# Norms of the delta rule: row sums in column groups and a row-group broadcast on TensorE

## The diff under test

The sums of squares are laid out in rows in place of columns. Four products of 32 columns of ones with two blocks of squares (512 columns) each write 32 equal rows of one bank, one group of 32 partitions for each pair of blocks, so that the whole bank is filled. They run together, after six half chunks of the projection, in place of four sets of eight products between them. The root is taken over the whole bank, 128 x 512, into the first two blocks of `nsq`; the reciprocal covers 128 x 512 and the scaling of the queries 64 x 512, both after the last convolution in place of ahead of it. The broadcast is four products, each with 32 rows of a broadcast column of the identity as weights and 32 rows of the norms as data.

```diff
--- before.py
+++ after.py
@@ -292,6 +292,7 @@
         m3 = Carve(arena)
         Y2 = m3.take(NT, D)
         nsq = Carve(arena, m3.at).take(8, T)
+        qk_rows = nsq[:, 0:2, :].rearrange("p b t -> p (b t)")
         cvin = Carve(arena, m3.at + KD * T).take(12, CONV - 1 + T)
         gA, gTT = m3.take(8, P), m3.take(8, P)
         gT_, gTTb, gATb, gAT21, gM, gMT, gW = (m3.take(8, HALF) for _ in range(7))
@@ -328,7 +329,6 @@
         egc = m3.take(8)
         rz = m3.take(NT, MH)
         mx = m3.take(2, 2, 2)
-        qk_norm = m3.take(NT * 8)
         ms2 = m3.take(8)
         assert m3.at <= ARENA - N_ROUTE
         over_masks = masks.rearrange("p w s n -> p (w s n)")
@@ -1104,7 +1104,7 @@
             in2_evac()
 
             act.wait_ge(lnorm_sum, 1)
-            nc.scalar.activation(qk_norm, bank[1][:, 0:NT * 8], ACT.Sqrt, bias=epsc).then_inc(lnorm_root, 1)
+            nc.scalar.activation(qk_rows, bank[1][:, :], ACT.Sqrt, bias=epsc).then_inc(lnorm_root, 1)
             conv_out(4)
             conv_out(5)
             in2_evac()
@@ -1793,11 +1793,11 @@
             convolve(4)
             link(v.tensor_tensor(gD, gD, bc(beta, 2, P), ALU.mult))
 
+            convolve(5)
             dve.wait_ge(lnorm_root, 1)
-            link(v.reciprocal(qk_norm, qk_norm))
-            qn = qk_norm.rearrange("p (t b) -> p t b", t=NT)[:, :, 0:4]
+            link(v.reciprocal(qk_rows, qk_rows))
+            qn = qk_rows[0:HALF, :]
             v.tensor_scalar(qn, qn, GD ** -0.5, None, ALU.mult).then_inc(lnorm_root, 1)
-            convolve(5)
 
             for j, i in enumerate((2, 3, 0, 1)):
                 dve.wait_ge(norms_spread, j // 2 + 1)
@@ -2437,14 +2437,12 @@
                     if j == 1:
                         ins.then_inc(chunk_used, 1)
 
-            def norm_sums(i):
-
-                pe.wait_ge(lnorm_sq, i + 1)
-                for b in (2 * i, 2 * i + 1):
-                    for t in range(NT):
-                        at = t * 8 + b
-                        ins = mm(bank[1][:, at:at + 1], nsq[:, b, t * P:(t + 1) * P], ones[:, 0:1],
-                                 start=True, stop=True)
+            def norm_sums():
+
+                pe.wait_ge(lnorm_sq, 4)
+                for i in range(4):
+                    ins = mm(bank[1][32 * i:32 * i + 32, :], ones[:, 0:32],
+                             nsq[:, 2 * i:2 * i + 2, :].rearrange("p b t -> p (b t)"), start=True, stop=True)
                 return ins
 
             in2(1)
@@ -2461,22 +2459,15 @@
                 ins = mm(bank[5 + p // 4][:, (p % 4) * P:(p % 4 + 1) * P], bc(g8[:, p], 1, P),
                          const[:, CN["upper"]], start=True, stop=True)
             ins.then_inc(g_done, 1)
-            norm_sums(0)
-            in2(2)
-            norm_sums(1)
-            in2(2)
-            norm_sums(2)
-            in2(2)
-            norm_sums(3).then_inc(lnorm_sum, 1)
+            in2(6)
+            norm_sums().then_inc(lnorm_sum, 1)
             in2(2)
 
             pe.wait_ge(lnorm_root, 2)
             pe.wait_ge(g_copied, 1)
             for i in (2, 3, 0, 1):
-                for b in range(2):
-                    for t in range(NT):
-                        ins = mm(bank[3 + i][:, b * T + t * P:b * T + (t + 1) * P],
-                                 bc(qk_norm[:, t * 8 + 2 * i + b], 1, P), ident, start=True, stop=True)
+                r = slice(32 * i, 32 * i + 32)
+                ins = mm(bank[3 + i][:, :], bc(ident[r, 32 * i], 1, P), qk_rows[r, :], start=True, stop=True)
                 if i % 2:
                     ins.then_inc(norms_spread, 1)
```

## The program it belongs to

```python
def l2norm(x):
    return x * lax.rsqrt(jnp.sum(x * x, axis=-1, keepdims=True) + 1e-6)
...
        gqkv = jax.nn.silu(causal_depthwise_conv(gqkv, conv_w[l]))
        gq, gk, gv = jnp.split(gqkv, 3, axis=-1)
        to_b = lambda t: t.reshape(B, S, GDN_HEADS, GDN_HEAD_DIM).astype(f32)
        gq = l2norm(to_b(gq)) * GDN_HEAD_DIM ** -0.5
        gk = l2norm(to_b(gk))
...
        o_b = gated_delta_rule(gq, gk, to_b(gv), log_decay, beta)
```

## The kernel as it stood

| | us |
|---|---|
| median of 3 executions | 1407.31 |
| lowest and highest | 1407.3, 1409.14 |
| the profiled execution, its own time | 1406.19 |
| span of its profile, first to last instruction | 1404.4 |
| PE busy in the span | 1176.0 (84%) |
| DVE busy | 706.5 (50%) |
| ACT busy | 389.2 (28%) |
| PE busy in the stretch from 984 to 1018 us | 34.00 of 34.00 |

### Its profile

The page is one execution under the profiler, slowest core; times in us unless marked ns, Lnnn a source line. Parts: engine busy times, 40 slices in busy tenths (PEclk is TensorE's granted clock), DMA queues, the critical chain, the costliest instruction groups (busy, mean ns, idle before and its releaser), DMA issues.

```text
span 1404.4 us, 16168 instructions
## 1 busy us (share of the span) xinstructions
PE 1176.0 (84%) x5988; PEld 725.1 (52%) x5988; DVE 706.5 (50%) x1837; ACT 389.2 (28%) x1084; POOL 289.6 (21%) x275
## 2 busy tenths in 40 slices
PE   5999999878999987778777778778999997767876
PEld 3887877764555532223322223227888874323332
DVE  2365522486676777767767776544631514111112
ACT  2113532222332333333323334222521512000002
POOL 0000000014434444444444444420030000000000
PEclk9999998999999999999999999999999998988999
DMA  8721236389999999999999999998320574999996
GB/s 350 307 79 60 91 136 284 136 344 376 421 421 421 420 422 420 422 420 409 421 419 415 415 418 399 421 383 332 121 91 31 192 317 194 425 423 424 427 424 272
DMA packets 60137, 453.06 MB, mean 323 GB/s; under 512 B 6688, under 2 KB 6944, under 8 KB 10016
## 3 DMA queue, kind: packets, MB, share of 16 engines
q0 software_dynamic: 36864, 268.45, 46.3%
q1 hardware_dynamic: 22768, 182.26, 32.0%
q10 hardware_dynamic: 432, 1.40, 0.2%
HBM read 451.03 MB, written 1.05 MB: 322 GB/s over the span
## 4 chain that ended last, share of the span: by engine, by line
PE 52%; DMA 35%; DVE 7%; ACT 4%; issue 2%; SPq 0%; DVEq 0%; ACTq 0%
DMA arena<-uv_in,arena 27%; PE bank L2346 12%; PE bank L2214 9%; DMA wring<-moe_in 5%; PE bank L2435 4%; PE bank L2309 3%; PE bank L2687 3%; PE bank L2701 3%; DVE arena L1716 2%; PE bank L2649 2%; DMA arena<-moe_in 2%; DMA wring<-stream_in 2%; PE bank L2676 2%; PE bank L2432 2%; PE bank L590 1%
## 5 line engine op out<-in xcount | busy, mean ns | idle before, releaser
L2346 PE MATMUL bank<-arena 128*128 128x512 f32 x1024 | 477.4, 609 | 118.4 <-ACT arena L1006 118.2
L1716 DVE CUSTOM_DVE_ANT_0 arena<-arena 128x1024 f32<-128x1024 f32 x256 | 313.9, 1226 | 199.1 <-DMA arena<-uv_in,arena 198.8
L732 POOL DMA_INDIRECT arena<-uv_in,arena x256 | 274.9, 1074 | 662.9 <-PE bank L2346 372.3
L2346 PEld LDWEIGHTS bank<-arena 128*128 128x128 f32 x1024 | 187.6, 192 | 379.7 <-ACT arena L1006 195.0
L998 ACT ACTIVATE arena<-arena 128x2 f32<-128x2 f32 x128 | 26.2, 205 | 419.6 <-DVE arena L1716 419.4
L2214 PE MATMUL bank<-wring,arena 128*128 128x256 f32 x608 | 134.5, 382 | 1.3 <-DVE arena L1314 1.3
L2214 PEld LDWEIGHTS bank<-wring,arena 128*128 128x128 f32 x608 | 115.8, 192 | 17.6 <-DMA wring<-stream_in 1.3
L1006 ACT ACTIVATE arena<-const,arena 128x128 f32<-128x128 f32 x256 | 86.7, 385 | 0.0
L2687 PE MATMUL bank<-arena 128*32 128x512 f32 x288 | 66.4, 615 | 11.3 <-DMA wring<-moe_in 7.9
L2309 PEld LDWEIGHTS bank<-arena,wring 128*128 128x128 f32 x384 | 57.8, 199 | 22.1 <-issue 19.6
L2309 PE MATMUL bank<-arena,wring 128*128 128x128 f32 (+1 forms) x384 | 64.1, 317 | 4.2 <-DVE arena L1544 4.2
(11 more groups left out here) (451 smaller groups left out, 1327.8 us busy)
## 6 DMA issues: line engine op xcount, KB each, us to landing
wring<-stream_in SPq DMA_DIRECT2D x67, 1024.0 KB, 8.9
arena<-moe_in SPq DMA_DIRECT2D x16, 2048.0 KB, 18.0
wring<-moe_in SPq DMA_DIRECT2D x16, 2048.0 KB, 19.3
arena<-moe_in SPq DMA_DIRECT2D x24, 1024.0 KB, 21.4
wring<-moe_in SPq DMA_DIRECT2D x10, 1024.0 KB, 24.5
arena<-uv_in,arena POOLq DMA_INDIRECT x256, 12.8
arena<-moe_in SPq DMA_DIRECT2D x6, 512.0 KB, 11.4
xT<-xT_in SPq DMA_DIRECT2D x1, 1024.0 KB, 5.2
```

The source lines that it names most:

```text
L732: pool.indirect_dma_start(G[:, j, :], None, uv_d, src).then_inc(gathered[j], 16)
L1716: v.tensor_tensor_reduce(out=junk, in0=G[:, j, 0:D], in1=h2[:, t, :], scale=1.0, scalar=0.0, op0=ALU.mult, op1=ALU.add, accum_out=dots[:, ...
L2346: ins = mm(bank[1 + 2 * tile + c][:, :], diag[:, j, :], G[:, j, D + c * 512:D + (c + 1) * 512], start=False, stop=False, skip_group_check= ...
```

## A guess before measuring

The prediction took the tensor engine to bound the kernel where the change acts. Savings of 2.45 us (sums) and 1.0 us (broadcast), less 0.1 us for a wait, gave 3.35 us and 1403.9 us, range 1402.4 to 1406.3.

## Timing with the edit

Change in run time: -0.3%.

| | before | after |
|---|---|---|
| median of 6 executions each, us | 1407.3 | 1402.9 |
| lowest and highest, us | 1405.56, 1409.14 | 1399.9, 1404.58 |
| ratio of the times, 95% interval | | 0.997 [0.9957, 0.9983] |
| span of the profile, us | 1404.4 | 1402.4 |
| end of the decay sums to the first key product, us | 34.99 | 31.27 |

A forecast was written before the change was run, and what follows sets the result against it.

The forecast's parts named there:

- The tensor engine bounds the kernel there, and what leaves it leaves the end: From the sums over projection halves to the broadcast: time leaving the tensor engine leaves the end, unless a later stage waits.
- later expert loads start earlier: Expert loads begin as computing frees their buffers, so they should start earlier too; no size given.
- The sums save 2.45 us: Sums of squares: four sets of one-column products, 3.37 us, become four 512-column products, 0.92 us; saves 2.45 us.
- The price behind that term: 512-column column-group products in the sums follow one another every 66.4/288 = 0.23 us, so four take 0.92 us.
- Only the first half of the broadcast matters: Key multiplication starts on the broadcast's first half, after 0.85 us in place of 1.83 us; saves about 1.0 us.
- Convolution, wide reciprocal and scaling nearly tie with the tensor engine's block: Ahead of the broadcast: 7.65 us up to the scaling's end against 7.93 us of the tensor engine's own work.
- 0.1 us for a wait: Taken off the saving for a small wait, since the reciprocal's path and the tensor engine's work nearly tie.
- The strongest way to end slower: Tensor engine's wait for the reciprocal lowers the clock; two 7.01 us blocks double; about 1411 us; slower overall: 0.05.

## Review

### Why the prediction was right

The main cause: four products that each use a quarter of the tensor engine's array run side by side and cost as much as one. The four sums of squares together took 0.99 us, one of them alone 0.97 us. They replaced 3.37 us of one-column products on an engine that never stood still there, and this is the larger part of the 4.4 us by which the median fell, from 1407.3 to 1402.9 us.

- *The tensor engine bounds the kernel there, and what leaves it leaves the end; later expert loads start earlier.* Right. Six kernels were profiled, with and without parts of the change. The stretch from the end of the decay sums, which stand just ahead of the change, to the next projection block behind the key products and the transposes of the keys was between 34.2 and 43.2 us long in them, and the rest of the program took 379.7 to 380.3 us each time. The first load of expert weights was issued 105.14 us after the end of the decay sums before the change and 101.66 us after it with the change, so the loads moved with the stretch and gave nothing back.
- *The sums save 2.45 us (3.37 against 0.92).* Right in size: 3.37 - 0.99 = 2.38 us, and another 0.2 us because three projection blocks no longer stand apart. With the four sums set between the blocks again, each took 0.97 us and the kernel took 1406.34 us, no different from before (ratio 0.9999 [0.9986, 1.0012]).
- *The price behind that term, 66.4/288 = 0.23 us a product.* The number was right by two errors that cancel. A product is two records in the profile, so the row divides by twice the number of products. And the busy time of this group counts stretches that another group of its line shares: in the chain after the change 64 records of the line took 7.12 us, 0.111 us each, so 0.22 us a product. With only one of the two seen, the term would have been out by a factor of two.
- *Only the first half of the broadcast matters; it lands after 0.85 us, the multiplication starts on it, and that is worth about 1.0 us.* The gain was near, 3.57 - 2.45 = 1.12 us up to the first key product, but by luck; the path was wrong on both sides. Before, the multiplication of the keys ended at 1020.04 + 1.28 = 1021.32 us, and the first key product started 0.46 us later, at 1021.78 us, right behind the whole broadcast (1018.21 + 3.57 us). So the whole broadcast set the time there, and taking it off the path was worth more than was counted. After, four row groups ran as one: the multiplications began 1.11 us after the broadcast's start in the chain, 0.26 us later than forecast, and ran on without a break. The two misses, 0.46 and 0.26 us, work against each other. The tensor engine then had nothing to do for 1.37 us, and its key products took 2.05 us after this pause where they take 1.78 to 1.79 us behind other work, so 0.26 us was given back that the sum didn't have. With each of the four broadcast products given all 128 rows in place of 32, so that none could run beside another, the broadcast took 3.48 us in place of 1.08, but the stretch grew by only 0.78 us.
- *Convolution, wide reciprocal and scaling nearly tie with the tensor engine's block; 0.1 us for a wait.* Right: the scaling ended at 1017.00 us and the block at 1017.27 us. The wait for which 0.1 us was taken off doesn't show: the chain goes from the block to the broadcast without a gap. The 3.35 us reciprocal is free only by this tie: with it taken three times the tensor engine waited 6.55 us and the kernel took 1411.57 us.
- *The strongest way to end slower: a long wait lowers the clock, two 7.01 us blocks double, about 1411 us.* It didn't occur in the changed kernel, whose granted clock was 1.00 from 1010 to 1026 us. With the reciprocal three times the clock did fall, to 0.50 in the wait, and 2.5 us were lost in the broadcast and the key products. The projection blocks that this way priced at half speed ran at full speed, since the clock was back by then. Its sum was off as well: two blocks of 7.01 us that double add 14.0 us, while 1411 is 7.1 us above the forecast; that fits two blocks of 3.46 us, which is what follows the key products. That the kernel with three reciprocals took 1411.57 us doesn't bear the figure out, as its time has 6.5 us of wait and 2.5 us of slow products in it.

In the chain of the kernel before, the row right behind the broadcast is that of the key products (start, us, what):

```profile
1021.78 1.79 PE bank L2487 x16
```

Up to the next projection block behind the key products the stretch fell by 37.65 - 34.18 = 3.47 us; 3.35 us was forecast. The medians fell by 4.4 us, and the interval of the ratio is 2.4 to 6.0 us. The rest, about 1 us, isn't explained: the part of the program behind the stretch shows little of it (379.96 us before, 379.76 us after), and the part ahead of it differs between profiles by more than that (985.5 to 990.0 us in six). The median less the stretch is 0.7 to 1.5 us lower than before in all five kernels that have the change whole or in part, so the rest seems to belong to what these share; the runs are too few to show it.

That the four row groups ran as one is read from the rows: the first multiplication began at 1018.38 us, just behind the last broadcast product, and 3.48/1.08 = 3.2 times is what running side by side gave, in fp32. The Trainium skill, page "TensorE: Matmul & The Clock Gate", section "Packing small matmuls — row/col tiling", says that small products on different tiles of the array overlap, and that they end in order with no difference between their ends. It gives 3.07 times for four row groups of 512 columns. The trace agrees with the end by its 1018.38 us, and its 3.2 times is near the 3.07.

### What to carry to other kernels

Where the tensor engine never stands still, count its products by the share of the array that each fills: four quarter-array products issued together cost about one (0.99 against 0.97 us), and the same four set apart cost four. A faster product helps only until another engine in the chain is the wait: row groups made the broadcast 2.4 us shorter (1.08 against 3.48 us for the same four products with all 128 rows), but the stretch only 0.78 us, because the multiplication behind it no longer had anything to run beside. And ask what the new layout makes wide on other engines: here a reciprocal of 3.35 us and the work around it fitted beside a 7.11 us block with 0.27 us to spare.

### What the runs showed of the hardware

A projection block behind a column-group sum took 7.11 us, where three in one piece took 6.91 us each; behind a set of one-column products in the kernel before it took 7.01 us. Behind the column-group sum its first weight load came late, as the timeline of the kernel with the four sums set between the blocks shows (start, us, engine, line, idle before it):

```profile
1006.97 6.77 PEld L2435 LDWEIGHTS bank<-arena,wring 128*128 128x128 f32 x32 [0.84 <-issue]
```

The weight loader stood for 0.84 us while the sum ran. The Trainium skill, page "TensorEngine Tiling (Array Packing)", section "Key Properties", says that a change of tiling mode drains the engine. The rows agree with that, but no run here parts it from other reasons for a late load.

In the kernel with the reciprocal taken three times, after a wait of 6.55 us, the granted clock stood at 0.50 through 2.09 us of products, another pause of 1.37 us and most of the key products, and was 1.00 for the projection block behind them. After the changed kernel's own pause of 1.37 us alone it stayed at 1.00.
